# A transformer block in one launch: even score banks, rounded factors, moved remainders and a last panel in three pieces

## The diff under test

The DVE and ACT programs take many splits at other places; the square of the last slice of x is added on VectorE, so the column sums take one operand where they took two, and they run one slice later; the factors are spread over the rows from a rounded and a remainder diagonal, each in fp32r; the window scores of a head fill two banks of 352 columns where it was 512 and 192; the remainders of the compressed probabilities lie below the rounded ones, and one matmul takes both; ScalarE issues the transfers of the first piece of x and of the columns; the last panel is worked in pieces of 512, 256 and 256 columns, and the last store is cut at 640.

```diff
@@ -196,10 +196,10 @@
...
-        kW, _ = place("kW", [P, GROUPS, WIN + CP], F32R)
+        kW, _ = place("kW", [P, GROUPS, 2, WIN // 2 + CP // 2], F32R)
...
-        vC, _ = place("vC", [CP, GROUPS, 2, HD], F32R)
+        vC, _ = place("vC", [P, GROUPS, 2, HD], F32R)
@@ -224,14 +224,18 @@
...
-        diag = at("diag", [P, TT, P], QH_AT)
+        diag_hi = at("diag_hi", [P, TT, P], QH_AT, F32R)
+        diag_lo = at("diag_lo", [P, TT, P], QH_AT + 4 * S, F32R)
+        ones_r = at("ones_r", [P, P], PTH_AT + 4608, F32R)
+        rstd_hi = at("rstd_hi", [P, TT], PTH_AT + 4608 + 4 * P, F32R)
+        rstd_lo = at("rstd_lo", [P, TT], PTH_AT + 4608 + 4 * P + 4 * TT)
@@ -295,6 +303,7 @@
@@ -394,6 +403,13 @@
...
+        def keys_at(which, rows, g, to):
+
+            return kS[rows, g, to] if which == "S" else kW[rows, g, to.start // (WIN // 2), 0:WIN // 2]
+
+        def compressed_at(rows, g):
+            return kW[rows, g, :, WIN // 2:]
+
@@ -434,6 +450,10 @@
...
+        def last_bank(i):
+
+            return ps[:, (6, 0, 1)[i], 0:LAST_CUTS[i].stop - LAST_CUTS[i].start]
@@ -462,9 +482,7 @@
...
-            sp.dma_start(cols[:], cols_in).then_inc(cols_ld, 16)
             load_early(PKA, 0)
-            load_x(0)
             load_x(1)
@@ -504,12 +522,14 @@
...
             for h in range(2):
                 sp.wait_ge(y_done[h], 1)
-                sp.dma_start(out[:, h * HALF:(h + 1) * HALF], y_out[:, h]).then_inc(out_st, 16)
+                cut = Y_CUTS[h]
+                sp.dma_start(out[:, cut], y_out[:, cut]).then_inc(out_st, 16)
...
 
...
+            pool.memset(ones_r[:].bitcast(F32), 1.0).then_inc(ones_set, 1)
@@ -580,6 +600,9 @@
...
+            k, tokens = PIECES[0]
+            nc.scalar.dma_start(x_raw[:, k, tokens], x_t[:, k, tokens]).then_inc(x_ld[0], 16)
+            nc.scalar.dma_start(cols[:], cols_in).then_inc(cols_ld, 16)
             act.wait_ge(ones_set, 1)
             nc.scalar.activation(act_junk[:], ones[:, 0:1], ACT.Sqrt)
             act.wait_ge(cols_ld, 16)
@@ -596,6 +619,10 @@
             act.wait_ge(col_sum, 1)
             nc.scalar.activation(rstd_col[:], ps[:, 6, 0:TT], ACT.Sqrt, scale=1.0 / D,
                                  bias=cols[:, C_EPS:C_EPS + 1]).then_inc(col_rms, 1)
+            act.wait_ge(ident_ld, 16)
+            act.wait_ge(col_rstd, 3)
+            for t in range(TT):
+                nc.scalar.activation(diag_lo[:, t], ident[:], ACT.Copy, scale=rstd_lo[:, t:t + 1]).then_inc(diag_lo_done, 1)
             split_mine(panel(PQ)[:2])
@@ -621,14 +648,14 @@
...
+            for rows in ROWS:
+                nc.scalar.activation(vC[rows, :, 0], ps[0:CP, 3, 2 * P:3 * P].rearrange("p (g d) -> p g d", g=GROUPS), ACT.Copy,
+                                     scale=0.5).then_inc(cv_hi, 1)
+            split_mine(panel(PU))
...
+                copy_hi(compressed_at(ROWS[g], g), c_k[ROWS[g], g].rearrange("e (b c) -> e b c", b=2)).then_inc(ck_hi, 1)
@@ -677,10 +704,11 @@
...
-            for r in range(GR):
+            for r in range(GR - 1):
                 win_exponentials(r)
             act.wait_ge(pooled_done, 1)
             gates_tanh(0)
+            win_exponentials(GR - 1)
             act.wait_ge(y_mm, 1)
@@ -754,15 +782,16 @@
...
-            for h in range(2):
-                act.wait_ge(x2_done, h + 1)
-                nc.scalar.activation(sq_junk[:, h], x2[:, h], ACT.Square, accum_out=sum3[:, h:h + 1]).then_inc(sum3_done, 1)
-            act.wait_ge(sum3_done, 2)
-            act.wait_ge(sum3_first, 1)
-            nc.scalar.activation(rms3[:], sum3[:, 1:2], ACT.Sqrt, scale=1.0 / D, bias=sum3[:, 0:1]).then_inc(rms3_done, 1)
+            for i, cut in enumerate(LAST_CUTS):
+                act.wait_ge(x2_done, i + 1)
+                nc.scalar.activation(sq_junk[:].rearrange("p h n -> p (h n)")[:, cut], x2[:, cut], ACT.Square,
+                                     accum_out=sum3[:, i:i + 1]).then_inc(sum3_done, 1)
+            act.wait_ge(sum3_done, 3)
+            act.wait_ge(sum3_first, 2)
+            nc.scalar.activation(rms3[:], sum3[:, 2:3], ACT.Sqrt, scale=1.0 / D, bias=sum3[:, 1:2]).then_inc(rms3_done, 1)
             act.wait_ge(rstd3_done, 1)
-            act.wait_ge(gained, 2)
-            nc.scalar.activation(y_out[:, 1], y_out[:, 1], ACT.Copy, scale=rms3[:]).then_inc(y_done[1], 1)
+            act.wait_ge(gained, 3)
+            nc.scalar.activation(y_out[:, Y_CUTS[1]], y_out[:, Y_CUTS[1]], ACT.Copy, scale=rms3[:]).then_inc(y_done[1], 1)
 
@@ -838,16 +866,21 @@
...
-            los(panel(PKB))
+            los(panel(PKB)[:2])
+            add_square(KT - 1)
+            los(panel(PKB)[2:])
             dve.wait_ge(x_lo_done, KT + 1)
             dve.tensor_copy(own[:, :, 1], x_lo[:, :, S - OWN:].bitcast(F32)).then_inc(own_lo_done, 1)
             los(panel(PV))
             dve.wait_ge(col_rms, 1)
             dve.reciprocal(rstd_col[:], rstd_col[:]).then_inc(col_rstd, 1)
             dve.wait_ge(col_rstd, 1)
+            dve.tensor_copy(rstd_hi[:], rstd_col[:]).then_inc(col_rstd, 1)
+            dve.wait_ge(col_rstd, 2)
+            dve.tensor_tensor(rstd_lo[:], rstd_col[:], rstd_hi[:].bitcast(F32), ALU.subtract).then_inc(col_rstd, 1)
             dve.wait_ge(ident_ld, 16)
-            dve.tensor_tensor(diag[:], ident[:].unsqueeze(1).broadcast_to([P, TT, P]),
-                              rstd_col[:].unsqueeze(2).broadcast_to([P, TT, P]), ALU.mult).then_inc(diag_done, 1)
+            dve.tensor_tensor(diag_hi[:], ident[:].unsqueeze(1).broadcast_to([P, TT, P]),
+                              rstd_hi[:].bitcast(F32).unsqueeze(2).broadcast_to([P, TT, P]), ALU.mult).then_inc(diag_done, 1)
             dve.tensor_scalar(half_rstd[:], rstd_col[:, TT - 1:TT], 0.5, None, ALU.mult).then_inc(half_done, 1)
             los(panel(PQ)[:2])
...
-            scores_ps = ps[:, 0:4].rearrange("p b n -> p (b n)")
-
-            def masked(h, branch, lo, hi, scores_lo, mask_lo, done):
-
-                dve.tensor_tensor_reduce(out=prob[:, h % GR, lo:hi], in0=scores_ps[:, scores_lo:scores_lo + hi - lo],
-                                         in1=mask[:, mask_lo:mask_lo + hi - lo], scale=1.0, scalar=-3e38, op0=ALU.add,
-                                         op1=ALU.max, accum_out=top[:, h, branch:branch + 1]).then_inc(done, 1)
+            def masked(h, branch, lo, hi, cols_of, mask_lo, done):
+
+                dve.tensor_tensor_reduce(out=prob[:, h % GR, lo:hi].rearrange("p (b n) -> p b n", b=2),
+                                         in0=ps[:, win_bank(h):win_bank(h) + 2, cols_of],
+                                         in1=mask[:, mask_lo:mask_lo + hi - lo].rearrange("p (b n) -> p b n", b=2), scale=1.0,
+                                         scalar=-3e38, op0=ALU.add, op1=ALU.max,
+                                         accum_out=top[:, h, branch:branch + 1]).then_inc(done, 1)
@@ -887,9 +920,8 @@
...
-                first = win_bank(h) * HALF
-                masked(h, WINB, S, S + WIN, first, 0, win_top)
-                masked(h, CMP, S + WIN, SROW, first + WIN, MASK_CMP, win_top)
+                masked(h, WINB, S, S + WIN, slice(0, WIN // 2), 0, win_top)
+                masked(h, CMP, S + WIN, SROW, slice(WIN // 2, (WIN + CP) // 2), MASK_CMP, win_top)
@@ -950,8 +982,8 @@
...
-                dve.tensor_tensor(ptl_parts[B % TURN_BUFS][0:n], turn_bank(B)[0:n], pth[0:n, B % TURN_BUFS].bitcast(F32),
-                                  ALU.subtract).then_inc(pt_lo, 1)
+                to = pth[CP:P, B % TURN_BUFS] if BLOCKS[i][2] == CMP else ptl_parts[B % TURN_BUFS][:]
+                dve.tensor_tensor(to, turn_bank(B)[0:n], pth[0:n, B % TURN_BUFS].bitcast(F32), ALU.subtract).then_inc(pt_lo, 1)
@@ -982,48 +1014,50 @@
...
-            dve.wait_ge(cv_hi, 1)
-            dve.scalar_tensor_tensor(vC[:, :, 1], ps[0:CP, 3, 2 * P:3 * P].rearrange("p (g d) -> p g d", g=GROUPS), 0.5,
-                                     vC[:, :, 0].bitcast(F32), ALU.mult, ALU.subtract).then_inc(cv_lo, 1)
+            for rows in ROWS:
+                dve.wait_ge(cv_hi, 2)
+                dve.scalar_tensor_tensor(vC[rows, :, 1], ps[0:CP, 3, 2 * P:3 * P].rearrange("p (g d) -> p g d", g=GROUPS), 0.5,
+                                         vC[ROWS[0], :, 0].bitcast(F32), ALU.mult, ALU.subtract).then_inc(cv_lo, 1)
             los(panel(PU)[:2])
-            dve.wait_ge(far_mm, 1)
-            dve.tensor_tensor(v_far[:], ps[:, 0, 0:FAR * P], rstd_row[:, 0:FAR * P], ALU.mult).then_inc(far_scaled, 1)
-            values_lo(3)
             dve.wait_ge(own_hi_done, 1)
             dve.wait_ge(own_lo_done, 1)
             dve.tensor_tensor(own_f[:], own[:, :, 0, HALO:].bitcast(F32), own[:, :, 1, HALO:].bitcast(F32),
                               ALU.add).then_inc(own_f_done, 1)
+            dve.wait_ge(far_mm, 1)
+            dve.tensor_tensor(v_far[:], ps[:, 0, 0:FAR * P], rstd_row[:, 0:FAR * P], ALU.mult).then_inc(far_scaled, 1)
+            los(panel(PU)[2:])
```

(148 more changed lines are left out.)

## The computation

```python
h = rmsnorm(x, norm1_g)
proj = h @ w_in           # q, six k/v parts of 128, 24 gates, pooling input u, 2 merge gates
k_cmp, v_cmp = compress_kv(k_c), compress_kv(v_c)        # 63 compressed tokens, small MLP
a = nsa_attention(q, k_cmp, v_cmp, k_s, v_s, k_w, v_w, gates) @ w_attn_proj
b = pool_mixer(u) @ w_pool_proj
x = x + (sigmoid(m0) * a + sigmoid(m1) * b) @ w_out
x = x + square(relu(rmsnorm(x, norm2_g) @ w_ff1)) @ w_ff2     # d_ff = 4096
return rmsnorm(x, final_g)
# attention: 8 heads of 64 in 2 groups; three softmaxes per head: all 1024 keys ("SLC"),
# the last 640 ("WIN") and the compressed ones ("CMP"), each weighted by its gate
```

## Baseline

| | before |
|---|---|
| median of 5 runs, us | 304.42 (303.91 to 330.23) |
| profiled execution, us | 304.31; span of its slowest core 302.5 |
| spans of the 8 cores, us | 296.4 to 302.5 |
| PE / DVE / ACT busy | 94% / 78% / 62% |
| chain that ended last | PE 57%, DVE 23%, DMA 10%, ACT 4%, issue 4% |
| DMA | 66.17 MB, mean 219 GB/s, 70.6% share |

### One profiled run, no edit

The page is one execution under the profiler, slowest core; times in us unless marked ns, Lnnn a source line. Parts: engine busy times, 40 slices in busy tenths (PEclk is TensorE's granted clock), DMA queues, the critical chain, the costliest instruction groups (busy, mean ns, idle before and its releaser), DMA issues.

```text
span 302.5 us, 3923 instructions; the slowest of 8 cores (296.4 to 302.5 us)
## 1 busy us (share of the span) xinstructions
PE 284.7 (94%) x1397; PEld 225.0 (74%) x1397; DVE 236.8 (78%) x365; ACT 188.1 (62%) x290; POOL 9.1 (3%) x16
## 2 busy tenths in 40 slices
PE   8999999999998979997999999998999999998892
PEld 8768987989997855684566687776888888876671
DVE  0589844997558896997869657888998988787883
ACT  2799421545456347776485485774976867676933
POOL 0000000000000190000000000000000000000000
PEclk9999969999999999999999999999999999999997
DMA  7999950069307999920595069999999999998201
GB/s 105 300 324 315 309 194 0 1 174 283 135 2 209 283 257 322 351 107 3 142 290 192 2 169 277 330 287 282 321 320 311 329 315 339 339 315 320 120 3 69
DMA packets 19826, 66.17 MB, mean 219 GB/s; under 512 B 2592, under 2 KB 2784, under 8 KB 19680
## 3 DMA queue, kind: packets, MB, share of 16 engines
q1 hardware_dynamic: 19808, 65.93, 70.6%
HBM read 65.40 MB, written 0.52 MB: 218 GB/s over the span
## 4 chain that ended last, share of the span: by engine, by line
PE 57%; DVE 23%; DMA 10%; ACT 4%; issue 4%; SPq 1%; ACTq 0%; DVEq 0%
PE ps L1166 13%; PE ps L1168 12%; PE ps L1167 12%; DVE w_lo L378 7%; DMA w_raw<-w_panels 6%; PE ps L1404 5%; DVE ptl L953 4%; DMA w_ka_raw<-w_k 3%; DVE prob L878 2%; DVE prob L914 2%; PE ps L1187 2%; PE ps L1435 1%; PE ps L1212 1%; PE ps L1214 1%; PE ps L1220 1%
## 5 line engine op out<-in xcount | busy, mean ns | idle before, releaser
L378 DVE TENSOR_TENSOR w_lo<-w_raw,w_hi 128x1024 fp32r<-128x1024 f32 x92 | 108.4, 1222 | 2.6 <-ACT w_hi L543 2.4
L543 ACT ACTIVATE w_hi<-w_raw 128x1024 fp32r<-128x1024 f32 x92 | 93.3, 1056 | 15.1 <-DMA w_raw<-w_panels 10.7
L640 ACT ACTIVATE prob<-prob,shift 128x1024 f32<-128x1024 f32 (+2 forms) x24 | 18.5, 770 | 15.6 <-DVE shift L894 8.3
L1166 PE MATMUL ps<-w_hi,x1Th 128*128 128x512 f32 x64 | 26.4, 412 | 1.6 <-DVE w_lo L378 1.5
L1166 PE MATMUL ps<-w_hi,hTh 128*128 128x512 f32 x64 | 25.7, 402 | 0.7 <-DVE hTl L1123 0.7
L1168 PE MATMUL ps<-w_hi,x1Tl 128*128 128x512 f32 x64 | 25.4, 397 | 0.0
L1167 PE MATMUL ps<-w_lo,x1Th 128*128 128x512 f32 x64 | 25.3, 395 | 0.0
L1168 PE MATMUL ps<-w_hi,hTl 128*128 128x512 f32 x64 | 25.1, 393 | 0.0
L1167 PE MATMUL ps<-w_lo,hTh 128*128 128x512 f32 x64 | 25.1, 393 | 0.0
L543 ACT ACTIVATE pth<-ps 128x512 fp32r<-128x512 f32 (+1 forms) x28 | 16.5, 597 | 12.0 <-PE ps L1435 11.7
L1404 PE MATMUL ps<-w_raw,own_f 128*128 128x512 f32 x48 | 22.4, 596 | 1.0 <-DVE top L869 1.0
(11 more groups left out here) (216 smaller groups left out, 604.1 us busy)
## 6 DMA issues: line engine op xcount, KB each, us to landing
w_raw<-w_panels SPq DMA_DIRECT2D x104, 512.0 KB, 17.1
x_raw<-x_t SPq DMA_DIRECT2D x7, 512.0 KB, 11.2
w_v_raw<-w_v SPq DMA_DIRECT2D x4, 280.0 KB, 12.9
w_ka_raw<-w_k SPq DMA_DIRECT2D x4, 256.0 KB, 10.8
w_kb_raw<-w_k SPq DMA_DIRECT2D x4, 256.0 KB, 15.9
w<-w SPq DMA_DIRECT2D x1, 1024.0 KB, 11.3
mask_sb<-mask SPq DMA_DIRECT2D x1, 608.0 KB, 14.3
x_raw<-x_t SPq DMA_DIRECT2D x2, 256.0 KB, 7.0
```

The lines of the kernel that those rows point to most:

```text
L378: eng.tensor_tensor(lo_of(n)[:, j], raw_of(n)[:, j], hi_of(n)[:, hi_at(n, j)].bitcast(F32), ALU.subtract).then_inc(lo_done, 1)
L543: return nc.scalar.activation(dst, src, ACT.Copy)
L640: return nc.scalar.activation(row, row, ACT.Exp, scale=slope(h), bias=shift[:, h, branch:branch + 1], accum_out=esum[:, h, branch:branch + 1])
L1166: nc.tensor.matmul(dst, a_hi, b_hi, start=first, stop=False, skip_group_check=True)
```

## A guess before measuring

No single engine bounds it: TensorE to about 107 us, VectorE where probabilities are turned, the weight stream from the mixers on. Terms sum to 10.2 us, less a fifth 8.1: 296.3 us, range 293.0 to 300.0.

## Measured

The edit saved 3.4% of the run time.

The kernel after takes 293.78 us (median of 6 runs, 292.26 to 294.18) against 304.31 us before (10 runs); the ratio is 0.9658, interval [0.9634, 0.9682]: 10.5 us less. In the profiled execution of after, cores 4 and 5 had their clock at 0.81 for 160 us, as happens in some executions of every kernel here, so cores 2 and 3 are read.

A forecast was written before the change was run, and what follows sets the result against it.

The forecast's parts named there:

- the sum of gains before the deduction: Whole kernel: the predicted gains of all terms added up, 10.2 us, before a fifth was taken off.
- Column sums: Sums' 32 matmuls (4.70 us) halved to about 1.8 us, clock falling less or not at all: 3.5 us together.
- ScalarE issues the first piece of x and the columns: Start of the kernel: ScalarE's issue of the first x was to save 0.7 us.
- The weight stream: From the mixers on it sets the pace; gains between the mixer quarters and the panels' end mostly aren't kept.
- Taking off a fifth for gains that meet the next wait: Whole kernel: deduction of a fifth from the 10.2 us sum, leaving 8.1 us.
- Factor rows in fp32r: Spreading the factors over the rows with fp32r matmuls: 0.6 us gained.
- Scores and window work: Scores: PU remainders ahead of the values and last window exponentials after the gate, 1.5 us gained.
- Turning: Turning of probabilities: splits leave the VectorE chain, 1.5 us in the first group, 1.2 us in the second.
- The merged compressed product: Compressed probabilities: one matmul takes rounded and remainder parts, 0.4 us gained.
- Even banks: Window scores in two equal banks: no gain, as the columns are as many.
- The end: x2, its square and final scaling on 256 and 384 or 640 columns instead of 512: 0.8 us gained.
- The way to a slower time that I named: First 34 us: late added square and diagonals stall TensorE, clock lost, second group's scores held up: 305.5 us; slower 0.03.

## Looking back

### Why the prediction was right, and where its steps were not

The time lay where I put it, 293.8 us in a range of 293 to 300 around 296.3, and the sum of gains before the deduction (10.2 us) is nearly the measured 10.5. That nearness is in part luck: on the slowest core of each profiled execution about 4.6 us were lost at the start and 3.6 won in the panels, and neither was in the sum.

**The main cause.** No single edit makes the 10.5 us. On core 2, which keeps its clock in both kernels, the gain is 9.6 us (296.4 to 286.8), and the two blocks that give most are the turning of the probabilities, 3.7 us (56.64 to 52.94), and the stretch from the second key panel to the compression with its column sums and factor rows, 2.25 us net. The turning loops were VectorE's and became TensorE's: with four splits (the subtractions on VectorE that make a weight's remainder) put back into the loops alone, that stage grew by 2.2 us and the chain ran through VectorE again. The rest of its 3.7 us stayed unisolated; the trace has a wait of 0.6 us for the gate's tanh gone and one product of 0.3 us less per group. The other 3.7 us are small: 1.3 before the first scores, 0.3 in the window work, 1.4 behind the first mixer product, 0.3 at the end, and 0.4 at the start, which is within the scatter of cores. On the slowest core (302.5 to 291.7 us) a lost clock after the sums went, 3.2 us, another at the start came, where the core took 4.6 us more, and the panels took 3.6 us less.

**Column sums, predicted 3.5 us for halving their 32 matmuls, with the clock lost less or not at all.** The mechanism is shown. Behind sums of 32 short matmuls the granted clock fell to 0.50 on five of eight cores before, on six of eight with each of the 16 sums done twice, and on seven of eight with the sums wholly as before; with 16 matmuls it stayed full on all of the 34 cores, in the traces of five executions, that had come to the sums at the full clock. (Of six that came to them at 0.81, two fell.) The price, 1.8 us on every core and 1.6 or 3.2 us more where the clock falls, makes 3.4 to 5.0 us on a core that lost it, and 1.8 on the others; the 3.5 fits the cores with the short fall, and the core from which it was read gave more. I had the clock fall after the sums; on core 4 it fell at 36.6 us, while they ran from 34.5 to 39.4. What TensorE did before the fall is the 32 matmuls of one column each, without a gap between them, and it was counted busy all through: with the sums doubled, 4.00 of 4.00 us from 38 to 42 us on core 4, where the mean granted clock was 0.64. The Trainium skill ("TensorE: Matmul & The Clock Gate", section "What's actually happening") says that the clock is set by how busy the array was recently; the runs here agree in that what the array had just done decided, and its busy count in the profile does not tell it.

**ScalarE issues the first piece of x and the columns, predicted 0.7 us faster.** This step failed, and by its sign. I took the issue as time saved and did not ask where the 11 KB of columns, which the first scaling needs, would stand. They went from 1.7–2.3 us to 7.0–11.4 us of landing. On core 2, which kept the clock, the late start (first key product at 9.7 us for 8.8) was made good by the second key panel; on three of eight cores TensorE waited 4 to 6 us after its warm-up products and lost its clock for 6.8 us, and the panel began at 37.0 to 37.7 us in place of 33.2: 4 us on the slowest cores, which set the time. With the columns alone back at the head of SyncE's queue, no core lost the clock there, the panel began at 31.8 to 33.7 us and the slowest core took 288.7 us in the profiled execution, against 291.7. That was on another chip, and relative to the kernel before on the same chip the time is no better (0.969, and 0.966 for after); so the loss is shown for the start, and not for the total. The Trainium skill ("DMA: Bandwidth & Descriptors", section "Issuing engines are not separate DMA queues") says that transfers issued by different engines interleave on the same 16 DMA engines and that issuing from several saves only the issue time; the 0.4 us that SyncE spends per issue against the 5 to 10 us lost in landing agree.

**The weight stream was to set the pace from the mixers on, so that gains made behind them mostly aren't kept.** This step failed. The DMA share stood at 1.00 between 190 and 270 us, and the last quarter took 19 us to land, but fetches are held back by slots that TensorE frees. The waits of TensorE and of SyncE's queue on core 2, before (182 to 290 us) and after (173 to 281 us), in us in total, times and the longest:

```profile
PE ps L1166 <- DVE w_lo L378: 0.7, 1, 0.7
PE ps L1492 <- DVE x L1096: 0.3, 1, 0.3
PE ps L1166 <- DVE hTl L1123: 0.3, 1, 0.3
...
SPq L463 <- PE ps L1168: 60.0, 48, 5.3
```

```profile
PE ps L1217 <- DVE hTl L1164: 0.3, 1, 0.3
...
SPq L483 <- PE ps L1219: 54.6, 46, 4.3
```

SyncE waited 60 us for TensorE. TensorE itself waited 1.3 us before (for a remainder, the residual and the turned hidden values) and 0.3 us after, in 108 us; and 1.36 us were gained between the first mixer product and the last matmul, for which I had put nothing. A busy queue with a long time to landing is not a limit while its consumer doesn't wait. The stream does hold single cores, and the prediction was read from such a one: core 4 before, the slowest, has the 19.26 us transfer on its chain, waited 3.7 us in the same stretch and needed 98.85 us for the panels where core 2 needed 95.50. Core 3 of after has a transfer of 20.5 us on its chain too and needed 95.24. Which core it is changes from execution to execution, and why after has less of it was not settled.

**Taking off a fifth for gains that meet the next wait.** It was too much. What met a wait was 0.34 us behind the factor rows, where the chain goes from the sums, now one slice later, over ScalarE and VectorE, and part of the splits. The 1.8 us of the sums came through to the end in full.

**The other terms.** Factor rows in fp32r: 0.6 predicted, 0.8 measured. Scores and window work: 1.5 predicted, 1.28 before the first scores (a wait of 1.0 us for the values' remainder is gone) and 0.3 up to the first turn. Turning: 1.5 and 1.2 predicted for the splits, 1.40 and 0.83 measured. The merged compressed product: 0.4 predicted; one product of 0.3 us is gone from each of the two groups, and what that brought by itself was not run. Even banks: nothing predicted, as the columns are as many; the two matmuls of a head's part step on in 0.32 us (0.16 each) in place of 0.345 (0.255 for 512 columns and 0.09 for 192), about 0.4 us over 16 pairs. Why is not shown. The end: 0.8 predicted, 0.34 measured, because operations on half the columns took well over half the time (0.48 for 0.75 us on VectorE).

The way to a slower time that I named, late diagonals stalling TensorE, did not come: the rows of factors began 8.64 us into the second key panel on all six cores read, with the sums' gain in full.

### What to carry to other kernels

Before a transfer is moved to another engine's queue, look at what waits for it first and what will stand before it there: a few KB needed by the first instruction belong at the head (11 KB landed in 2.5 to 3.7 us at the head of SyncE's queue and in 6.4 to 11.4 us behind a piece of x on ScalarE's). The runs of 32 one-column matmuls cost twice here, by themselves and by the clock afterwards, so add on VectorE while it has slack. Whether a saturated weight stream limits a stage is read from the consumer's waits, not from the share of the DMA engines.

### What the runs showed of the hardware that I had not expected

- The granted clock fell in the midst of matmuls that followed each other without a gap: with each column sum done twice, on core 4, the sums began at 36.57 us, the clock was at half from 39.1 us for 6.8 us, and 512-column products then stepped on in 0.43 us in place of 0.23.
- In one execution some cores have the clock's fall and others, with the same program, do not: behind 32 sum matmuls it came on five, six and seven of eight cores in three executions, and for 3.4 or 6.8 us. At the start it came on 15 of 40 cores with the columns late and on 2 of 24 with the columns first; all 17 had waited 1.8 us or more after their warm-up products.
- Half-clock stretches also came in the turning loops, at 134 to 140 us, on one core before and on two with the four splits put back, and on none of the 48 cores in the six traces where TensorE's waits in the loops were cut.
